# A two-layer decoder step on 8 cores: the first layer's transposes go from TensorE to the DMA engines, with another order of the slot

**Trace summary.** How to read it: one execution, slowest core, us unless ns; L and a number is a source line. 1 busy time by engine, 2 the same in 40 slices (tenths; PEclk the granted TensorE clock), 3 DMA queues, 4 the chain that set the end, 5 groups by cost and what they waited for, 6 DMA issues and landing times. The chain is left out here.

```text
span 2705.1 us, 50405 instructions; the slowest of 8 cores (2689.3 to 2705.1 us)
## 1 busy us (share of the span) xinstructions
PE 2271.8 (84%) x13558; PEld 1036.5 (38%) x13558; DVE 1557.5 (58%) x2627; ACT 1553.8 (57%) x3176; POOL 1113.0 (41%) x1141
## 2 busy tenths in 40 slices
PE   2778589999999999999994048999999999999974
PEld 1333234344444444444441013444444444444433
DVE  1556356666444444444442226877778777778753
ACT  3665354555566666666662336766666666666631
POOL 0658122232122122221210026776767776777640
PEclk9999899999999999999997568999999999999985
DMA  4555224343100001000003932434333343333421
GB/s 121 200 178 185 92 95 136 127 140 122 40 32 32 32 32 47 32 32 32 32 32 126 289 94 54 83 85 90 77 77 83 81 97 75 77 83 83 87 67 61
DMA packets 260995, 239.48 MB, mean 89 GB/s; under 512 B 202081, under 2 KB 206817, under 8 KB 260658
## 3 DMA queue, kind: packets, MB, share of 16 engines
q1 hardware_dynamic: 260722, 236.26, 31.3%
HBM read 135.67 MB, written 57.15 MB: 71 GB/s over the span
## 5 line engine op out<-in xcount | busy, mean ns | idle before, releaser
L708 PE MATMUL bank<-Wa_in,uT 128*128 128x512 bf16 x2720 | 638.7, 381 | 0.1
L1097 POOL TENSOR_SCALAR Sbf<-S,ebl 128x512 bf16<-128x512 f32 x128 | 200.6, 1567 | 830.2 <-DVE S L1008 783.5
L1397 PE MATMUL bank<-Wb_in,uTb 128*128 128x512 bf16 x2112 | 508.5, 385 | 8.2 <-DVE kn L1546 4.7
L708 PEld LDWEIGHTS bank<-Wa_in,uT 128*128 128x128 bf16 x2720 | 253.7, 98 | 295.0 <-issue 18.2
L1397 PEld LDWEIGHTS bank<-Wb_in,uTb 128*128 128x128 bf16 x2112 | 193.6, 99 | 250.6 <-issue 52.2
L1520 ACT ACTIVATE PT<-bank 128x1024 bf16<-128x1024 f32 x256 | 260.9, 1019 | 33.4 <-PE bank L1426 33.2
L1579 DVE TENSOR_TENSOR PT<-PT,LU 128x1024 bf16<-128x1024 bf16 x256 | 245.7, 960 | 48.6 <-ACT PT L1520 45.2
L1447 PE MATMUL bank<-Wb_out,ogTb 128*128 128x512 bf16 x1024 | 245.9, 384 | 11.6 <-DMA ogTb<-ogb 9.8
L810 PE MATMUL bank<-Wa_out,ogT 128*128 128x512 bf16 x1056 | 251.8, 382 | 1.9 <-DVE ogT L1026 1.0
L1645 POOL TENSOR_TENSOR qm<-qm,qm 128x512 f32<-128x512 f32 x132 | 215.9, 1635 | 24.9 <-DVE qm L1563 24.9
L1657 POOL TENSOR_TENSOR ogb<-onrm,sgate 128x512 bf16<-128x512 f32 x128 | 157.7, 1232 | 104.6 <-DVE onrm L1593 104.1
(11 more groups left out here) (243 smaller groups left out, 3966.0 us busy)
## 6 DMA issues: line engine op xcount, KB each, us to landing
xb<-h1s SPq DMA_DIRECT2D x35, 512.0 KB, 3.6
xt<-x_main SPq DMA_DIRECT2D x33, 512.0 KB, 3.6
h1s<-xt SPq DMA_DIRECT2D x33, 512.0 KB, 2.6
wst<-a_w_in SPq DMA_DIRECT2D x32, 512.0 KB, 6.1
Ss<-state_s SPq DMA_DIRECT2D x64, 256.0 KB, 2.9
st_s<-Ss SPq DMA_DIRECT2D x64, 256.0 KB, 3.0
xb<-b_w_in SPq DMA_DIRECT2D x32, 512.0 KB, 6.3
y_main<-xb SPq DMA_DIRECT2D x32, 512.0 KB, 2.6
```

Source lines behind the costliest of these rows:

```text
L708: last = pe.matmul(bk[bank][:, :], lhsT=uT[m_ % 2][:, k, :], rhs=Wa_in[:, k, c0:c0 + 512], start=k == 0, stop=k == 7)
L1097: pool.tensor_scalar(out=Sbf[h][:, :], in0=S[h][:, :], scalar1=ebl[m_ % 3][:, h:h + 1], scalar2=None, op0=ALU.mult).then_inc(a["Sbf"].sem, 1)
L1397: last = pe.matmul(bk[bank][:, :], lhsT=uTb[fj(j) % 2][:, k, :], rhs=W[:, k, c0:c0 + 512], start=k == 0, stop=k == 7)
```

**Old kernel.**

| what | value |
|---|---|
| time, median of 3 runs | 2705.88 us (2704.61 to 2708.93) |
| the profiled execution's own time | 2706.82 us, span 2705.1 us |
| TensorE busy over the span | 2271.8 us (84%) |
| VectorE, ScalarE, GpSimd busy | 58%, 57%, 41% |
| first layer | about 302 to 1440 us |
| TensorE busy in 900 to 1360 us | 458.93 of 460 us, granted clock 1.00 |
| TensorE busy in 480 to 900 us | 407.36 of 420 us, granted clock 1.00 |
| DMA transposes of the second layer | 2.5 to 3.3 us from issue to landing (medians) |
| ScalarE's V cast (L903) | 582 ns, mean |

**Task.**

```python
def gla_mixer(h, state0, norm_g, w_in, w_gate2, b_gate, out_norm_g, w_out):
    u = rmsnorm(h, norm_g)
    q, k, v, gate, g_low = split(u @ w_in)            # 512, 512, 2048, 2048, 16 columns
    log_a = log_sigmoid((g_low @ w_gate2 + b_gate)) / 16
    # per chunk: scores of q*exp(b) and k*exp(-b), state' = exp(b_last)*state + k^T v
    o, state = gla_recurrence(q * 128 ** -0.5, k, v, log_a, state0)
    o = rmsnorm(o, out_norm_g)
    return (o * silu(gate)) @ w_out, state
```

**Change tried.** The transposes of the first layer are issued by SyncE as DMA transposes, straight from SBUF to SBUF; TensorE's transposes and the copies behind them are gone. Block m + 2's input is transposed in slot m, behind the last gate product of the slot. `gl` moves behind the second V product, so that it stands directly ahead of `z` for TensorE; `AT` moves to the end of the slot; the load of x moves from the start of the slot into its middle.

```diff
     a_xs = Signal(nc, "a_xs", unit=16)
+    a_uT = Signal(nc, "a_uT", unit=16)
+    a_qkT = [Signal(nc, f"a_qkT{i}", unit=16) for i in range(2)]
+    a_ogT = [Signal(nc, f"a_ogT{i}", unit=16) for i in range(2)]
...
     order_a = [("load", m_) for m_ in range(5)]
-    order_a += [("rms", 0), ("xT", 0), ("rms", 1), ("gl", 0), ("q", 0), ("z", 0), ("k", 0), ("b", 0), ("bl", 0), ("qt", 0),
+    order_a += [("rms", 0), ("xT", 0), ("rms", 1), ("xT", 1), ("gl", 0), ("q", 0), ("z", 0), ("k", 0), ("b", 0), ("bl", 0), ("qt", 0),
                 ("kt", 0), ("v", 0, 0), ("qkT", 0), ("v", 0, 1), ("AT", 0)]
     for m_ in range(MLAST + 2):
         F, O = m_ + 1, m_ - 1
@@ -588,14 +591,14 @@
             spots = [[("xoT", 0)], [("xoT", 1)], [("xy", 0)], [], [("xy", 1)], [], [("xstore", 0)], []]
         else:
             spots = [[]] * 8
-        order_a += ([("load", m_ + 2)] if m_ >= 3 else []) + [
-            ("xT", F), ("g", m_, 0), ("o", m_, 0), ("d", m_, 0), ("silu", m_, 0), ("gl", F), ("v", m_, 1), *spots[0],
-            ("oT", O, 0), ("oT", O, 1), ("og", m_, 0), ("z", F), ("g", m_, 1), ("o", m_, 1), ("d", m_, 1), ("silu", m_, 1),
-            ("y", O, 0, 0), ("og", m_, 1), *spots[1], ("b", F), ("v", m_, 2), *spots[2], ("bl", F), ("g", m_, 2), ("o", m_, 2),
+        order_a += [
+            ("oT", O, 0), ("oT", O, 1), ("g", m_, 0), ("o", m_, 0), ("d", m_, 0), ("silu", m_, 0), ("v", m_, 1),
+            *spots[0], ("gl", F), ("og", m_, 0), ("z", F), ("g", m_, 1), ("o", m_, 1), ("d", m_, 1), ("silu", m_, 1),
+            ("y", O, 0, 0), ("og", m_, 1), *([("load", m_ + 2)] if m_ >= 3 else []), *spots[1], ("b", F), ("v", m_, 2), *spots[2], ("bl", F), ("g", m_, 2), ("o", m_, 2),
             ("d", m_, 2), ("silu", m_, 2), ("y", O, 0, 1), ("hb", O, 0), ("og", m_, 2), *spots[3], ("q", F), ("qt", F), *spots[4],
-            ("v", m_, 3), *spots[5], ("rms", m_ + 2), ("k", F), ("kt", F), ("o", m_, 3), ("d", m_, 3), ("y", O, 1, 0), *spots[6],
-            ("qkT", F), ("g", m_, 3), ("AT", F), ("silu", m_, 3), *spots[7], ("y", O, 1, 1), ("og", m_, 3), ("hb", O, 1),
-            ("store", O), ("v", F, 0)]
+            ("v", m_, 3), *spots[5], ("rms", m_ + 2), ("k", F), ("kt", F), ("o", m_, 3), ("d", m_, 3), ("y", O, 1, 0), ("qkT", F),
+            *spots[6], ("g", m_, 3), ("xT", m_ + 2), ("silu", m_, 3), *spots[7], ("y", O, 1, 1), ("og", m_, 3), ("hb", O, 1),
+            ("store", O), ("AT", F), ("v", F, 0)]
...
+                elif op == "xT":
+                    m_ = st[1]
+                    sp.wait_ge(*a["xn"](m_))
+                    sp.wait_ge(*a["gp"](m_ - 2, 3))
+                    sp.dma_start_transpose(out=uT[m_ % 2][:, :, :], in_=xn[:, :]).then_inc(a_uT.sem, 16)
+                elif op == "qkT":
+                    m_ = st[1]
+                    sp.wait_ge(*a["qt"](m_))
+                    sp.wait_ge(*a["op"](m_ - 3, 3))
+                    if m_ == 2:
+                        sp.wait_ge(*a["qts"](0))
+                        sp.wait_ge(*a["at"](0))
+                    sp.dma_start_transpose(out=qkT[m_ % 2][:, 0:4, :], in_=qt[:, :]).then_inc(a_qkT[0].sem, 16)
+                    sp.wait_ge(*a["kt"](m_))
+                    sp.wait_ge(*a["at"](m_ - 2))
+                    sp.dma_start_transpose(out=qkT[m_ % 2][:, 4:8, :],
+                                           in_=(kt[m_ % 2] if m_ else ktS)[:, :]).then_inc(a_qkT[1].sem, 16)
+                elif op == "oT":
+                    f, half = st[1] - 1, st[2]
+                    sp.wait_ge(*a["og"](f, 2 * half + 1))
+                    sp.wait_ge(*a["yp"](f - 1, 1))
+                    sp.dma_start_transpose(out=ogT[:, 8 * half:8 * half + 8, :],
+                                           in_=og[:, 1024 * half:1024 * half + 1024]).then_inc(a_ogT[half].sem, 16)
...
-                if op == "xT":
-                    pe.wait_ge(*a["xn"](m_))
+                if op == "gl":
+                    pe.wait_ge(*a_uT(m_))
                     pe.wait_ge(*a["atm"](m_ - 1))
-                    for k in range(8):
-                        last = pe.transpose(out=bkb(B_C)[:, k * 128:(k + 1) * 128], in_=xn[:, k * 128:(k + 1) * 128],
-                                            identity=ident[:, :])
-                    last.then_inc(a["xT"].sem, 1)
-                elif op == "gl":
-                    pe.wait_ge(*a["uT"](m_))
                     for k in range(8):
                         last = pe.matmul(bk[B_C][0:16, 0:128], lhsT=Wa_in[:, k, 5120:5136], rhs=uT[m_ % 2][:, k, :],
...
-                elif op == "qkT":
-                    src_k = kt[m_ % 2] if m_ else ktS
-                    pe.wait_ge(*a["kt"](m_))
+                elif op == "AT":
+                    pe.wait_ge(*a_qkT[0](m_))
+                    pe.wait_ge(*a_qkT[1](m_))
                     pe.wait_ge(*a["ebl"](m_))
-                    for h in range(4):
-                        pe.transpose(out=bkb(B_C)[:, h * 128:(h + 1) * 128], in_=qt[:, h * 128:(h + 1) * 128],
-                                     identity=ident[:, :])
-                    for h in range(4):
-                        last = pe.transpose(out=bkb(B_C)[:, (4 + h) * 128:(5 + h) * 128],
-                                            in_=src_k[:, h * 128:(h + 1) * 128], identity=ident[:, :])
-                    last.then_inc(a["qkTp"].sem, 1)
-                elif op == "AT":
-                    pe.wait_ge(*a["qkT"](m_))
                     for h in range(4):
                         last = pe.matmul(bk[B_C][:, h * 128:(h + 1) * 128], lhsT=qkT[m_ % 2][:, 4 + h, :],
...
-                elif op == "oT":
-                    half = st[2]
-                    pe.wait_ge(*a["og"](f, 2 * half + 1))
-                    if half == 0:
-                        pe.wait_ge(*a["hb"](f - 1, 1))
-                        b_ = B_Y
-                    else:
-                        pe.wait_ge(*ja_free(st))
-                        b_ = ja(st)
-                    for k in range(8):
-                        last = pe.transpose(out=bkb(b_)[:, k * 128:(k + 1) * 128],
-                                            in_=og[:, (half * 8 + k) * 128:(half * 8 + k + 1) * 128],
-                                            identity=ident[:, :])
-                    last.then_inc(a["oT"].sem, 1)
                 elif op == "y":
                     half, part = st[2], st[3]
                     if part == 0:
-                        pe.wait_ge(*(a["hb"](f, 0) if half else a["ogTd"](f)))
-                    elif half == 0:
-                        pe.wait_ge(*a["ogTa"](f))
+                        pe.wait_ge(*a["hb"](f + half - 1, 1 - half))
+                    if half == 0:
+                        pe.wait_ge(*a_ogT[part](f))
                     for k in range(8 * part, 8 * part + 8):
...
-                elif op == "qkT":
-                    act.wait_ge(*a["qkTp"](m_))
-                    act.wait_ge(*a["op"](m_ - 3, 3))
-                    if m_ == 2:
-                        act.wait_ge(*a["qts"](0))
-                    act.copy(out=qkT[m_ % 2][:, :, :],
-                             in_=bkb(B_C).rearrange("p (k t) -> p k t", k=8)).then_inc(a["qkT"].sem, 1)
...
-                elif op == "oT" and st[2] == 1:
-                    act.wait_ge(*a["oT"](f, 1))
-                    act.wait_ge(*a["yp"](f - 1, 1))
-                    act.copy(out=ogT[:, 8:16, :],
-                             in_=bkb(ja(st)).rearrange("p (k t) -> p k t", k=8)).then_inc(a["ogTa"].sem, 1)
...
-                elif op == "xT":
-                    dve.wait_ge(*a["xT"](m_))
-                    dve.wait_ge(*a["gp"](m_ - 2, 3))
-                    dve.tensor_copy(out=uT[m_ % 2][:, :, :],
-                                    in_=bkb(B_C).rearrange("p (k t) -> p k t", k=8)).then_inc(a["uT"].sem, 1)
...
-                    dve.wait_ge(*a["xT"](m_ - 1))
+                    dve.wait_ge(*a_uT(m_ - 1))
...
+                    dve.wait_ge(*a_qkT[1](m_ - 2))
```

More of the change, by code:

```diff
@@ L560, in build_program @@
     a = {}
-    for name, per in (("sq", 1), ("rrl", 1), ("rr", 1), ("xn", 1), ("xT", 1), ("uT", 1), ("gl", 1), ("glT", 1),
+    for name, per in (("sq", 1), ("rrl", 1), ("rr", 1), ("xn", 1), ("gl", 1), ("glT", 1),
                       ("kp", 1), ("z", 1), ("lze", 1), ("lz", 1), ("hi", 1), ("lo", 1), ("b", 1), ("enb", 1), ("bl", 1),
[1 row of a table removed]
[1 row of a table added]
                       ("atm", 1), ("vp", 4), ("v", 4), ("dp", 4), ("S", 4), ("Sbf", 4), ("op", 4), ("gp", 4), ("sqo", 4),
[1 row of a table removed]
-                      ("ogTd", 1), ("ogTa", 1), ("yp", 2), ("hb", 2), ("fin", 1),
+                      ("rol", 4), ("ro", 4), ("sga", 4), ("sgb", 4), ("sg", 4), ("silu", 4), ("og", 4),
+                      ("yp", 2), ("hb", 2), ("fin", 1),
                       ("qts", 1), ("qms", 1), ("ssb", 1), ("km", 1), ("rd", 1), ("gr", 1), ("sdec", 1), ("snew", 1),
@@ L614, in build_program @@
     order_a = [st for i, st in enumerate(order_a) if there(st) or i == first_v01]
```

(16 more changed lines are left out.)

**Forecast.** TensorE was taken to set the pace in the first layer. Start +41, late slots -5, sample-tile slots -16 and scores +3 gave +23 us, 2729 us, range 2696 to 2750 us; chance of slower 0.78.

**Outcome.** The edit cost 1.1% of the run time.

The changed kernel takes 2732.49 us (median of 4 runs, 2729.39 to 2745.6), the kernel before 2705.84 us in the same comparison: ratio 1.0106, 95% interval [1.0072, 1.014]. It is slower by about 1%, where 2729 us was forecast. The profiled execution took 2729.39 us, its slowest core a span of 2727.5 us.

What follows compares the result with a forecast made beforehand.

Steps and rivals of the forecast that it cites:

- that step: Start of the first layer: block 0's transpose queues behind eight cache copies, first product at about 354.5 instead of 313.3, +41 us.
- the way out: Start of the layer: block 0's transpose does not queue behind the copies, the 41 us fall away, 2688 us; chance of faster 0.17.
- A late slot: First layer: 32 transposes go (1.75 us), but z waits 1.8 us; about -0.2 us a slot, -5 us for 25.
- The cause of the wait: Late slot: z, right behind gl, waits 1.8 us while ScalarE finishes head 0, the V cast and the gl copy.
- The slots with sample tiles: Eight first-layer slots: a tile fills part of z's wait and uT copy waits go; 2 us each, -16 us.
- The scores' wait for the transposed keys: First layer: the scores (AT) wait for transposed keys that land just before they are needed; +3 us in all.

**Why the prediction was right, and where its steps missed.**

**The main cause, as forecast in size.** The changed kernel is slower (ratio 1.0106, +26.6 us) because the transposed input of the first block, which TensorE used to make itself, now comes by a DMA that lands only after 42.5 us, while eight cache copies of 4 MB in all are under way and TensorE has nothing to do. The first z product (the second step of the forget gate) comes 43.6 us later (316.6 to 360.2 us, mean of the cores); +41 us was forecast, from a state load that the kernel before issued at the same place and that took 41.5 us. With the copies left out the first z came at 322.0 us and the changed kernel took 0.9966 of the kernel before, interval [0.9937, 0.9994]; the kernel before without its copies stayed at 1.001 [0.9985, 1.0036]. So the copies cost the old kernel nothing that can be told from the noise and the new one 38 us.

**The reason given for that step was not the one that decides.** The prediction said that the transpose would stand in SyncE's queue behind the copies, and it named as the way out that it does not queue, as the copies run on few engines. Standing behind them in one queue is not needed for the delay. With the copies issued by ScalarE, in a queue of their own, TensorE waited 58.9 us for the transpose (57.5 us in the changed kernel) and the time was 2730.39 us. In the changed kernel itself a state load that was issued ahead of the copies landed only after 47.8 us (9.8 us in the kernel before), and the transpose began at once: 459 small packets moved in 316 to 321 us, 28 in the next 33 us, and 646 in the 4 us after that, when the copies were through. Nor are few engines a way out: the copies keep a quarter of the 16 DMA engines busy (DMA share 0.25 over 320 to 350 us), and the transpose waited all the same. The Trainium skill says in DMA: Bandwidth & Descriptors, section Issuing engines are not separate DMA queues, that transfers of ScalarE, SyncE and GpSimd "will ultimately run on the same 16 DMA engines". The trace agrees, as far as the copies in ScalarE's queue delayed what SyncE had issued. The same page, in Why a DMA increments its semaphore by 16 and not by 1, says that a transfer is split over the largest number of engines up to 16 that divides the slowest dimension of both sides: 4 for the 4 sequences of a copy, and 4 again for its 124 rows. The trace agrees: with the dimensions turned so that a copy moves in rows of 1 KB, the share was 0.27, and the time 1.011 of the kernel before. That time says little of the delay itself, since SyncE then took 5.3 us to issue each copy and issued the transpose some 34 us later. What holds back the rest of the transpose while three quarters of the engines are free stays open, and so does whether it would pass if the copies were spread over all 16 engines; no run shows it.

**A late slot saves more than forecast.** Forecast was -0.2 us a slot: 32 transposes go, but z has to wait for ScalarE's copy of the gl result. Measured: a slot takes 30.04 us instead of 30.84, -0.80 us. (1.75 us saved against a wait of 1.8 us, as the prediction sets them side by side, would give nothing; the -0.2 comes out of its own times as 0.88 us for the 16 transposes outside the stretch from the readout of head 0 to z, less 0.63 us by which that stretch grows.) The wait is there, but it is 1.07 us. The mis-sized term is the time from the readout to z: 4.64 us were counted, 4.14 were measured, 4.01 in the kernel before. ScalarE does the V cast and the gl copy in 0.87 us from the start of its last step for head 0 to the end of the copy (1313.23 to 1314.10 us); 1.0 us had been counted, since its operations overlap. z starts 0.14 us after the end of the copy; 0.30 us had been counted. And the readout starts some 0.2 us later against ScalarE's work, behind the mask of the scores, which the change has moved to the slot's end. TensorE itself needs 3.07 us from the readout to the end of gl, where 2.8 were counted, so it has less to wait for. The cause of the wait was right: with gl moved ahead of the second V product, so that z no longer stands behind it, z still waited 0.49 us for ScalarE and the kernel took 1.0047 of the kernel before; with the copy on VectorE besides, the wait was gone and the ratio 1.0011 [0.9979, 1.0043].

**The slots with sample tiles** were forecast to save 2 us each, 16 us in all. Nine slots at the start saved 11.2 us on core 5 (349.6 to 338.3 us), 1.25 us each. Over the whole stage the saving is 28.5 us, where 18 us were counted.

**The scores' wait for the transposed keys** (+3 us forecast) showed at 3.3 us in the first prompt block, where little work stands between, at 0.2 to 1.9 us in the sample block, and at most 0.7 us in any slot after that (0.3 us in the late ones). Not counted was that the readout waits for the mask of the scores, 3.3 us in all on core 5.

**What was not counted at all** are two smaller losses. At the end of the first layer TensorE waits 10.43 us for the last transposed readout, where the kernel before waited 2.99 and 0.95 us for its own, and the stage is 4.0 us longer. And the second layer, whose instructions the change leaves as they were, takes 4.3 us more for its blocks (988.1 to 992.4 us, mean of the cores). The five other variants of the changed kernel took 988.6 to 992.7 us there, and the kernel before without its copies 987.1 us, so part of it may be scatter. The cause of this is open.

**Why the number fits.** +43.6 - 28.5 + 4.0 - 1.2 + 4.3 + 1.2 is +23.4 us in the mean span; the forecast was +41 - 5 - 16 + 3 = +23 us. The start was right to 3 us, the slots gave 10 us more than forecast, and nearly as much was lost in stages that the forecast left out. The sum is closer than its terms, and that is luck.

**What to carry to other kernels.**

A transfer that the first product of a stage waits for has to be looked at together with all that is under way on the DMA engines at that moment, also what was issued by others and was harmless so far because nothing waited for it: here 4 MB of copies on a quarter of the engines, worth nothing in one kernel and 38 us in the other. Another queue did not help here; issuing the copies at another time is what to try next, as leaving them out gave the 38 us back, but no run moved them.

When work is taken off the engine that sets the pace, look at what the removed work had been covering. Here z waited 1.07 us for ScalarE when it stood right behind gl, and still 0.49 us with 1.73 us of work between them: the list of the engine between two dependent products decides how long the second one waits.

**What the runs showed of the hardware that was not expected.**

- Copies in one queue delay transfers of another: with the copies in ScalarE's queue, issued at the same time as the loads of x in SyncE's, these took 43.9 us to land, against 8.5 us where the copies were issued behind them.
- A DMA transpose of 256 KB that is issued while such copies run starts at once and then stalls: 459 small packets in the first 5 us, 28 in the next 33 us, 646 in the 4 us after the copies' end. A state load issued ahead of the copies in the same queue landed after 47.8 us with it; without the transpose, in the kernel before, after 9.8 us.
- The same copies keep about as many engines busy in pieces of 63 KB as in rows of 1 KB (DMA share 0.25 and 0.27 over 320 to 350 us, 110 and 97 GB/s). But SyncE took some 5.3 us to issue each copy in rows and 0.6 us in long pieces, and what stood behind them in its list was issued that much later.
- ScalarE starts its next independent operation before the last one has ended: 0.14 us after the start of a 0.20 us step, and 0.48 us after the start of a 0.59 us cast.
